# A hybrid RWKV, stick-breaking and MoE trunk on one core: the first norm's waits and order, and the last norm by tile

### What is the reference?

```python
def _rms_norm(x, g):
    y = xf * lax.rsqrt(jnp.mean(xf * xf, axis=-1, keepdims=True) + NORM_EPS)
    return y * g
...
    hn = _rms_norm(h, norm_mix[i])
...
    h_prev = jnp.pad(h, ((0, 0), (1, 0), (0, 0)))[:, :-1]
    dx = h_prev - h
    xr, xw, xk, xv, xa, xg = [h + dx * mix[i] for i in range(N_MIX)]
    r = (xr @ wr)
    w_log = -softplus(-(w0 + tanh(xw @ w1) @ w2)) - 0.5
...
    return _rms_norm(h, norm_final)
```

### Which lines change?

It has six parts.

- The eight loads that fill `gainT` and `mixT` count on a semaphore of their own, `gains_in`; `small_in` keeps the other 13. The order of the loads stays.
- POOL builds the identity first, and PE's first norm waits for it alone (`const_step` at 3); it waits for `const_ready` behind that norm.
- The evacuations of the first norm wait for `gains_in`.
- DVE's odd evacuations move into the loop that makes `dx`, which now goes chunk by chunk: 16 instructions in the place of two.
- `prm_vec` moves behind the first four mixtures.
- At the end each tile has its own root (with the mean and the epsilon in it) and its own reciprocal, and row scale and norm vector are applied in one instruction for a tile.

```diff
-                sp.dma_start(gainT[:, n, :], g.rearrange("(p k) -> p k", k=KC)).then_inc(S("small_in"), 16)
-            sp.dma_start(mixT[:, :, :], A["rw_mix"][0].rearrange("i (p k) -> p i k", k=KC)).then_inc(S("small_in"), 16)
+                sp.dma_start(gainT[:, n, :], g.rearrange("(p k) -> p k", k=KC)).then_inc(S("gains_in"), 16)
+            sp.dma_start(mixT[:, :, :], A["rw_mix"][0].rearrange("i (p k) -> p i k", k=KC)).then_inc(S("gains_in"), 16)
...
-        SMALL = 16 * (7 + 1 + 7 + 6)
+        GAINS, SMALL = 16 * (7 + 1), 16 * (7 + 6)
...
+            pool.memset(ident[:, :], 0.0).then_inc(S("const_step"), 1)
+            n[0] += 1
+            sel(ident[:, :], ALU.not_equal, 1.0, 0, [[-1, P]], 1)
-            for m, v in ((ident, 0.0), (ident2, 0.0), (ones, 1.0), (hones, 1.0), (U16s, 1.0), (U64s, 1.0),
+            for m, v in ((ident2, 0.0), (ones, 1.0), (hones, 1.0), (U16s, 1.0), (U64s, 1.0),
...
-            sel(ident[:, :], ALU.not_equal, 1.0, 0, [[-1, P]], 1)
...
         def rwkv_mix_vec(vec):
-            vec.wait_ge(S("small_in"), SMALL)
+            vec.wait_ge(S("gains_in"), GAINS)
             for k in range(KC):
+                if k % 2:
+                    xT_evac(vec, "mix0", xT, 1, (k,))
                 xT_there(vec, "mix0", k)
-            vec.tensor_tensor(dx[:, :, 1:T], xT[:, :, 0:T - 1], xT[:, :, 1:T], ALU.subtract).then_inc(S("dx_ready"), 1)
-            vec.tensor_scalar(dx[:, :, 0:1], xT[:, :, 0:1], -1.0, None, ALU.mult).then_inc(S("dx_ready"), 1)
-            vec.wait_ge(S("dx_ready"), 2)
+                vec.tensor_tensor(dx[:, k, 1:T], xT[:, k, 0:T - 1], xT[:, k, 1:T], ALU.subtract)\
+                    .then_inc(S("dx_ready"), 1)
+                vec.tensor_scalar(dx[:, k, 0:1], xT[:, k, 0:1], -1.0, None, ALU.mult).then_inc(S("dx_ready"), 1)
...
                 for k in range(KC):
+                    if n == 0:
+                        vec.wait_ge(S("dx_ready"), 2 * (k + 1))
...
             for n in range(4):
                 mix(n, *MIXES[n])
+            prm_vec(vec)
             left_sums(vec, "wr", RK_S1)
...
         def final_act(act):
             act.activation(warm[:, :], gn_eps[:, :], ACT.Sqrt).then_inc(S("table_warm"), 1)
-            norm_act(act, "final", h, tnF, lambda e, t: e.wait_ge(S("h_moe1"), t + 1))
+            for t in range(NT):
+                act.wait_ge(S("h_moe1"), t + 1)
+                square(act, "final", h, tnF, t)
+                act.wait_ge(S("norm_squares"), TILE0["final"] + t + 1)
+                act.activation(rms[:, t:t + 1], sumsq[:, t:t + 1], ACT.Sqrt, scale=1.0 / C, bias=ffn_eps[:, :])\
+                    .then_inc(S("norm_scale"), 1)
 
         def final_vec(vec):
-            norm_vec(vec, "final", h, tnF)
             vec.wait_ge(S("final_gain_in"), 16)
             for t in range(NT):
+                vec.wait_ge(S("norm_scale"), 3 * NIDX["final"] + t + 1)
+                vec.reciprocal(rstd[:, t:t + 1], rms[:, t:t + 1]).then_inc(S("norm_rows"), 1)
                 vec.wait_ge(S("norm_rows"), ROWS0["final"] + t + 1)
-                vec.tensor_tensor(tnF[:, t, :], tnF[:, t, :], gF, ALU.mult).then_inc(S("result"), 1)
+                vec.scalar_tensor_tensor(out=tnF[:, t, :], in0=h[:, t, :], scalar=rstd[:, t:t + 1], in1=gF,
+                                         op0=ALU.mult, op1=ALU.mult).then_inc(S("result"), 1)
...
-            act.wait_ge(S("small_in"), SMALL)
+            act.wait_ge(S("gains_in"), GAINS)
             xT_evac(act, "mix0", xT, 0)
...
         def _(pe):
+            pe.wait_ge(S("const_step"), 3)
+            norm_pe(pe, "mix0", tn0)
             pe.wait_ge(S("const_ready"), 1)
-            norm_pe(pe, "mix0", tn0)
             rwkv_proj_pe(pe)
...
             norm_vec(vec, "mix0", h, tn0)
-            vec.wait_ge(S("small_in"), SMALL)
-            xT_evac(vec, "mix0", xT, 1)
-            prm_vec(vec)
             rwkv_mix_vec(vec)
```

More of the change, by code:

```diff
@@ L470, in norm_pe, with xT_evac @@
                 ins.then_inc(S("norm_turned"), 1)
-        def xT_evac(eng, name, dst, which):
+        def xT_evac(eng, name, dst, which, ks=None):
             nt = dict(NORMS)[name]
-            for k in range(which, KC, 2):
+            for k in ks or range(which, KC, 2):
                 n = TPOSE0[name] + k
```

### What did one profiled run look like?

One profiled execution on the slowest core, in us unless ns is written; L12 is line 12 of the kernel. 1 busy time (PEld: TensorE's weight loads), 2 busy tenths in 40 slices (PEclk: granted clock), 3 DMA queues, 4 the chain that ended last, 5 costly groups with the idle time before them and its releaser, 6 DMA issues.

```text
span 1753.1 us, 28204 instructions
## 1 busy us (share of the span) xinstructions
PE 1568.8 (89%) x12141; PEld 953.5 (54%) x12141; DVE 833.0 (48%) x1416; ACT 421.3 (24%) x833; POOL 165.1 (9%) x185
## 2 busy tenths in 40 slices
PE   4999989998799999879877899999999996988785
PEld 2786468887474685444323368745558544333332
DVE  5651766664384625444222174447643554431225
ACT  2103245554300212211000130117421312100002
POOL 2000132330000000011111100000000001111101
PEclk8999999999799999969998999999999996999898
DMA  7026200000532521259999952220024124999994
GB/s 241 1 96 240 90 3 4 4 4 4 216 116 76 214 74 52 101 225 412 423 424 423 371 199 96 96 95 2 1 109 180 25 87 171 391 423 425 425 413 185
DMA packets 81503, 312.89 MB, mean 178 GB/s; under 512 B 17776, under 2 KB 18856, under 8 KB 56608
## 3 DMA queue, kind: packets, MB, share of 16 engines
q1 hardware_dynamic: 69280, 282.76, 41.1%
q0 software_dynamic: 10944, 24.10, 3.7%
q10 hardware_dynamic: 1152, 4.19, 0.6%
HBM read 305.81 MB, written 33.29 MB: 193 GB/s over the span
## 4 chain that ended last, share of the span: by engine, by line
PE 70%; issue 7%; DVE 5%; ACT 4%; DMA 1%; POOL 1%; PEld 0%; DVEq 0%; POOLq 0%; ACTq 0%
PE PS L2482 14%; PE PS L615 13%; PE PS L748 10%; PE PS L1275 7%; PE PS L2507 6%; PE PS L1609 2%; PE PS L572 2%; PE PS L2467 2%; PE PS L586 2%; PE PS L1585 1%; PE PS L1857 1%; PE PS L1878 1%; PE PS L511 1%; PE PS L1868 1%; PE PS L2025 1%
## 5 line engine op out<-in xcount | busy, mean ns | idle before, releaser
L748 PE MATMUL PS<-arena,ring 128*128 128x256 f32 x1152 | 251.2, 379 | 0.0
L748 PEld LDWEIGHTS PS<-arena,ring 128*128 128x128 f32 x1152 | 218.4, 190 | 31.2 <-issue 1.4
L615 PE MATMUL PS<-ring,arena 128*128 128x512 f32 x400 | 177.8, 596 | 0.7 <-ACT arena L1823 0.7
L2482 PE MATMUL PS<-ring,arena 128*64 128x512 f32 x512 | 127.8, 657 | 43.6 <-issue 40.5
L2482 PE MATMUL PS<-arena 128*64 128x512 f32 x512 | 125.7, 647 | 21.1 <-issue 18.3
L2490 DVE TENSOR_TENSOR arena<-PS,arena 128x256 f32<-128x256 f32 x32 | 13.6, 424 | 252.5 <-PE PS L2497 232.4
L615 PEld LDWEIGHTS PS<-ring,arena 128*128 128x128 f32 x400 | 75.5, 192 | 89.0 <-issue 88.0
L2482 PEld LDWEIGHTS PS<-ring,arena 128*64 128x64 f32 x512 | 43.0, 151 | 126.5 <-issue 122.8
L2487 ACT ACTIVATE arena<-PS 128x256 f32<-128x256 f32 x32 | 12.3, 384 | 359.1 <-PE PS L2482 359.1
L2482 PEld LDWEIGHTS PS<-arena 128*64 128x64 f32 x512 | 42.8, 148 | 102.4 <-issue 98.9
L572 PE MATMUL PS<-arena,ring 128*128 128x512 f32 (+1 forms) x256 | 84.5, 492 | 0.0
(11 more groups left out here) (326 smaller groups left out, 2413.4 us busy)
## 6 DMA issues: line engine op xcount, KB each, us to landing
arena<-in_moe_w SPq DMA_DIRECT2D x96, 1024.0 KB, 16.2
ring<-in_moe_w SPq DMA_DIRECT2D x96, 1024.0 KB, 14.7
ring<-in_sb_wqkv SPq DMA_DIRECT2D x6, 2048.0 KB, 9.2
ring<-in_xa_wkv SPq DMA_DIRECT2D x4, 2048.0 KB, 15.6
ring<-in_xa_wq SPq DMA_DIRECT2D x4, 2048.0 KB, 8.7
ring<-in_xa_wo SPq DMA_DIRECT2D x4, 2048.0 KB, 14.5
h<-in_x SPq DMA_DIRECT2D x8, 512.0 KB, 5.0
ring<-in_rw_wr SPq DMA_DIRECT2D x2, 2048.0 KB, 14.4
```

The costliest lines, as they stand in the source:

```text
L615: ins = pe.matmul(PS[:, BANK_OF[g], :], rows(k), cols[:, k, :], start=(k == 0 and not grows), stop=(k == 3), skip_group_check=grows)
L748: ins = pe.matmul(PS[:, BANK_OF[g], M * c:M * c + M], rows[:, k, o:o + P], cols[:, k, :], start=(c + k == 0 and not grows), stop=(k == 3), ...
L2482: ins = pe.matmul(bank(2, 2, F)[r, :, :], xgT[p][:, k, r], w[a][:, :, k, :], start=(k == 0), stop=(k == KC - 1))
```

### What were the times without the change?

| | us |
|---|---|
| median of 3 runs | 1757.02 (1753.58 to 1759.72) |
| the profiled execution | 1754.93 |
| its span, first to last instruction | 1753.1 |
| PE busy | 1568.8 (89%) |
| DVE busy | 833.0 (48%) |
| ACT busy | 421.3 (24%) |
| POOL busy | 165.1 (9%) |

### What was expected?

PE's chain bounds most of the span, with a load, evacuation and difference path at the start and DVE and ACT at the end. Gains of 8.1 + 3.1 = 11.2 us gave 1743.7 or 1745.8, forecast 1745 us, range 1740 to 1750.

### Did it help?

The kernel now needs 0.66% less time.

| | before | with the change |
|---|---|---|
| median, us | 1756.88 (10 runs, 1751.41 to 1763.14) | 1747.36 (10 runs, 1737.08 to 1749.76) |
| ratio | | 0.9934, 95% interval 0.9918 to 0.9950 |
| profiled execution, us | 1754.93 | 1748.31 |

What follows compares the result with a forecast made beforehand.

Steps and rivals of the forecast that it cites:

- The path: Start: load, evacuations and turns, differences, mixes, PE; end: DVE and ACT alone. Gains 8.1 and 3.1 us, 11.2 in all.
- The clock rival: PE's clock holds through the LoRA part: 2.4 us more gained, 1742.6 us; chance 0.21.
- The identity: Start, PE's first turns: waiting for the identity and not the last mask is worth 0.1 us, as normed rows hide it.
- The norm vectors' own wait: Start, first evacuations: `gains_in` has landed by 14.2 us and costs nothing, hidden behind the normed rows by some 3 us.
- The rival in which it doesn't part the loads: `gains_in` comes only with all small loads at 20.71 us: 4.7 us gained, 1752.3 us; chance 0.04.
- The first evacuation: Start, ACT: begins at about 14.2 us, behind the last normed row tile at 13.78, one matmul and a handover.
- The differences: Start, DVE: evacuations and differences chunk by chunk take 9.4 us; mixes begin at 24.4 us instead of 32.48, 8.1 earlier.
- The rule that spoke against the cut: Fixed latency per DVE instruction, (N + 151) / 0.96 ns: the difference chain would take 9.9 us, the whole gain 10.7.
- The short vectors: Start, DVE: their 0.45 us leave the path, hidden in the wait ahead of the sums of `wr`, 2 us left.
- LoRA and the clock: PE's LoRA part stays 21.6 us, `wr` begins at 46.8; the clock falls again in the pause, nothing counted.
- the slow rival: PE stays at half clock through the LoRA part: net 5.5 us lost, 1762.5 us; chance 0.02.
- The end: Final norm: roots by tile and one pass with two products, 1.5 us a tile, gain 3.1 us (2.7 to 3.5).

Runs made afterwards that it cites:

- part 5, the mask: The late pads kernel, with PE's first norm waiting for the last mask (const_ready) again; one run, 1744.15 us.
- the start alone: The changed kernel's start with the old end (old final_act and final_vec); 1749.39 us, ratio 0.9955 to the kernel before.
- the late pads: The changed kernel with POOL's two memsets that pad LoRA weights moved behind the first group of `wr`; 1745.40 us, ratio 0.9935.
- experiment 8: The woven order kernel plus ten extra PE turns of the identity in PE's pause ahead of the LoRA matmuls; 1740.50 us, ratio 0.9904.
- the woven order: The late pads kernel with each tile's final scaling behind the next tile's add; 1740.60 us, ratio 0.9895; run again 1743.38, 0.9923.

### Why was the prediction right, point by point?

*The path.* What was said of the start and end holds: the two parts are independent, and 173.3 us behind the start pass it on unchanged. The expected 11.2 us stand against 9.5 between the medians and 11.6 by the ratio, and 1745 against 1747.4. At the marks it is 6.6 us at `wr` and 3.9 at the end in the first profile, 10.5 in all, and 13.0 where the rows pass ahead of the memsets. That the total came so close is partly luck: two steps below erred in opposite ways, and the middle varies by as much as the whole gain. (The clock rival's 1742.6 is 2.4 below my 1745; against the median, as I wrote, it would be 1743.4.)

*The identity* was costed at 0.1 us and gives 0.0 (part 5, the mask). *The norm vectors' own wait* was costed at no waiting at all, and none is seen; undone, it costs 5.2 us of the start. The rival in which it doesn't part the loads falls.

*The first evacuation* at 14.2 us did not hold in the profile shown: it stands at 16.37. Of the 2.2 us, 1.5 are the rows' delay by the memsets and 0.4 their later start. I had noted that POOL's sum of work is unchanged and only asked what waits for it, not what runs beside it. In the executions where the rows pass first it stands at 13.90 to 14.8.

*The differences* were 9.4 us and are 8.5. The sizes were off in both small terms: a difference of 511 columns is followed after 0.61 us (I took 0.63) and the single column after 0.06 (I took 0.15, from a row whose successor waited for it). The two misses, 2.2 us late and 0.9 short, partly cancel: the mixes were put at 24.4 and came at 25.61 in the first profile, at 23.13 and 23.62 in others.

The rule that spoke against the cut, of the Trainium skill, VectorE: DVE Perf Modes, in the section on the TRN2 errata, gives by its formula an estimate of 0.69 us for 511 columns. The trace has that duration (L851, 0.69), but the next instruction, which doesn't wait for it, starts 0.61 us after its start, so 0.08 of it is hidden. The 9.9 us that I worked out by it came to 8.5.

*The short vectors* are hidden as said: 2.4 us of waiting are left in the sums.

*LoRA and the clock.* I left this part at 21.6 us and it took 21.9 in the changed profile, 7 slow passes against 6; the slow rival stayed away too. The number is right, the reason only in part: I let the clock fall in the pause behind the turns. Before, the last turns were 0.11 us apart; in the changed profile they were 0.21 apart to the last chunk, so by their spacing PE came to the pause at 1.2 GHz and had no full clock to lose. In the start alone and the late pads it went as I assumed: turns 0.11 apart at the end, the first LoRA passes 0.43 apart, then slow ones. All other profiles have 20.6 to 22.1, but for experiment 8. There the pause is filled and the slow passes are gone, in one profile; whether they come from the pause or from too little work before it, that run doesn't tell apart.

*The end* was put at 3.1 us and is 3.6 on DVE and 0.3 on the way out; a tile takes 1.39 us, not 1.5, for reciprocal and product overlap more. What I did not foresee is that the last adds would wait for PE; where they do, the woven order pays 2.5 us, where the expert rows come late it doesn't.

### What carries over to other kernels?

The longest wait in a profile need not be on the path: PE's 13.3 us for a mask were worth nothing, since the rows it would turn came as late, while ACT's 10.1 us for a shared semaphore were worth 5 to 6. When a wait is opened, look at what else runs in the time that becomes critical, on other engines too: two harmless memsets became 1.5 us of the path. Where a kernel's middle varies by 9 us from one execution to the next, read a small change at the marks right behind it. And read a new order from a mark that it doesn't move: the stretch behind the last add became shorter even where the end came no earlier.

### What did the runs show of the hardware that I had not expected?

*DVE's row scaling and POOL's memsets hold each other up.* Four float32 scalings of 128x1024 out of and into SBUF take 2.74 us alone, 2.9 beside POOL's small sums and 4.4 with two memsets of 64x1024 among them; a memset takes 0.95 us alone and up to 1.38 beside the rows. Each of the two memsets lengthened one row by 0.77 us. So the engines do not meet at semaphores only, as I had it at the start. The Trainium skill, Advanced Engine Details and Errata, section on miscellaneous facts, says that POOL shares a read and a write interface with DVE, and that this conflicts with DVE instructions in a 2-port mode or with two SBUF inputs. The slow rows agree with a conflict; in which mode they ran, no run here shows.

*The recorded clock can be silent.* In the changed kernel the granted clock stands at 1.00 from the start on, for instance in these stretches of PE (busy, instructions, clock, share of DMA, GB/s):

```profile
28.00:29.00 1.00, 1.00 (x2) 1.00 1.05 385
...
30.00:31.00 1.00, 1.00 (x3) 1.00 1.06 389
```

yet its LoRA passes there are 0.85 us apart, as they were at a recorded 0.50 before, and the turns ahead of them 0.21 us, as against 0.11 in the last turns of before. By the passes PE ran at 1.2 GHz. Until a trace has its first change of the clock (here behind 220 us), the spacing of equal matmuls is the better reading.
